# Hybrid encoder layer on eight cores: VectorE's scaled product of the next tile moved ahead of its copy of this tile's transposes in stage 1

**Profile.** The page is one execution under the profiler, slowest core; times in us unless marked ns, Lnnn a source line. Parts: engine busy times, 40 slices in busy tenths (PEclk is TensorE's granted clock), DMA queues, the critical chain, the costliest instruction groups (busy, mean ns, idle before and its releaser), DMA issues.

```text
span 3104.0 us, 49448 instructions; the slowest of 8 cores (3084.0 to 3104.0 us)
## 1 busy us (share of the span) xinstructions
PE 2741.8 (88%) x16357; PEld 1355.7 (44%) x16357; DVE 1348.0 (43%) x1906; ACT 1070.6 (34%) x2097; POOL 600.3 (19%) x700
## 2 busy tenths in 40 slices
PE   5777777764889999898999999999899999999998
PEld 3444445442344444444444444444444444444443
DVE  3656544433453452533525335362343624446242
ACT  4656544333241332413324132241323413234131
POOL 2343233432410121201112011120111201112000
PEclk9999888875799999999999999999999999999999
DMA  7776888776963344243442434424243352433423
GB/s 200 213 222 184 252 249 224 173 188 193 152 156 123 129 129 156 81 130 120 132 154 82 138 113 136 141 96 149 99 135 133 103 166 85 138 120 116 156 76 121
DMA packets 162914, 455.14 MB, mean 147 GB/s; under 512 B 34965, under 2 KB 55725, under 8 KB 161907
## 3 DMA queue, kind: packets, MB, share of 16 engines
q1 hardware_dynamic: 142303, 381.14, 38.2%
q0 software_dynamic: 17200, 59.13, 9.3%
q10 hardware_dynamic: 3168, 11.72, 1.0%
HBM read 400.03 MB, written 96.72 MB: 160 GB/s over the span
## 4 chain that ended last, share of the span: by engine, by line
PE 68%; SPq 2%; issue 2%; DVE 1%; POOL 1%; ACT 1%; another core or an unknown queue 0%; DMA 0%; POOLq 0%; DVEq 0%; ACTq 0%
PE ps L1367 21%; PE ps L1353 19%; PE ps L1309 10%; PE ps L1334 4%; PE ps L1294 3%; PE ps L1323 2%; PE ps L1318 2%; PE ps L1267 2%; SPq L1398 2%; PE ps L1240 2%; PE ps L1260 1%; DVE sb L1548 1%; PE ps L1276 0%; ACT L1484 0%; POOL mT L1652 0%
## 5 line engine op out<-in xcount | busy, mean ns | idle before, releaser
L1367 PE MATMUL ps<-sb,sb 128*128 128x512 bf16 x3072 | 666.9, 379 | 0.4
L1353 PE MATMUL ps<-sb,sb 128*128 128x512 bf16 x2688 | 623.6, 387 | 5.5 <-DMA sb<-wup_bf 5.5
L1367 PEld LDWEIGHTS ps<-sb,sb 128*128 128x128 bf16 x3072 | 299.7, 98 | 365.6 <-issue 5.9
L1555 DVE TENSOR_TENSOR sb<-ps,sb 128x512 f32<-128x512 f32 x192 | 132.5, 691 | 643.7 <-PE ps L1367 567.0
L1353 PEld LDWEIGHTS ps<-sb,sb 128*128 128x128 bf16 x2688 | 265.9, 99 | 333.8 <-issue 32.7
L1606 DVE TENSOR_TENSOR sb<-sb 128x512 bf16<-128x512 f32 x384 | 258.4, 701 | 292.5 <-ACT sb L1525 289.7
L1525 ACT ACTIVATE sb<-ps 128x512 f32<-128x512 f32 x384 | 225.4, 598 | 428.9 <-PE ps L1353 412.9
L1626 POOL TENSOR_TENSOR sb<-sb,sb 128x512 bf16<-128x512 bf16 x184 | 210.2, 1162 | 744.3 <-ACT sb L1475 744.2
L1309 PE MATMUL ps<-sb,sb 128*128 128x512 bf16 x1536 | 348.4, 380 | 0.0
L1652 POOL TENSOR_TENSOR mT<-sb,sb 128x512 bf16<-128x512 f32 x96 | 121.2, 1262 | 1104.5 <-DVE sb L1589 1104.5
L1463 ACT ACTIVATE xn<-sb 128x1024 bf16<-128x1024 f32 x48 | 50.1, 1045 | 636.0 <-DVE sb L1555 636.0
(11 more groups left out here) (124 smaller groups left out, 2712.5 us busy)
## 6 DMA issues: line engine op xcount, KB each, us to landing
sb<-wup_bf SPq DMA_DIRECT2D x192, 512.0 KB, 3.4
sb<-wdn_bf SPq DMA_DIRECT2D x192, 512.0 KB, 3.3
sb<-xsr SPq DMA_DIRECT2D x81, 512.0 KB, 5.1
sb<-xp SPq DMA_DIRECT2D x64, 512.0 KB, 8.3
yp<-sb SPq DMA_DIRECT2D x32, 512.0 KB, 3.1
xnT_scr<-sb SPq DMA_DIRECT2D x48, 256.0 KB, 7.8
sb<-xnT_scr SPq DMA_DIRECT2D x12, 1024.0 KB, 11.4
us<-u_s SPq DMA_DIRECT2D x19, 432.0 KB
```

The lines of the kernel that those rows point to most:

```text
L1353: ins = e.matmul(b.tile[:, :], lhsT=wups[j % 3][:, kt, (f % 2) * 128:(f % 2 + 1) * 128], rhs=xnT[st % 2][:, :, kt, :], start=(kt == 0), st ...
L1367: ins = e.matmul(b.tile[:, :], lhsT=actT[:, i * 4 + f, t * 128:(t + 1) * 128], rhs=wdns[j % 4][:, f, :], start=(i == 0 and f == 0), stop=( ...
L1555: e.tensor_tensor(out=x_, in0=b.tile[:, :], in1=x_, op=ALU.add).then_inc(b.free, 1)
```

**Starting point.**

| | value |
|---|---|
| median of 2 timed runs | 3140.39 us (3112.12 to 3168.65) |
| the profiled execution | 3105.57 us, span 3104.0 us |
| spans of the 8 cores | 3084.0 to 3104.0 us |
| TensorE, VectorE, ScalarE, GpSimd busy | 88%, 43%, 34%, 19% of the span |
| TensorE busy from 60 to 290 us | 174.90 of 230 us |
| TensorE busy from 290 to 690 us | 288.25 of 400 us, granted clock 0.85 |

**Reference program.**

```python
def rms_norm(x, g):
    y = x * lax.rsqrt(jnp.mean(x * x, axis=-1, keepdims=True) + 1e-6)
    return y * g
def mixer_block(h, ...):
    z = rms_norm(h, norm_g) @ w_in             # q | k | v | u | gates
    q, k = rope_partial(q, pos), rope_partial(k, pos)
    a = window_attention(q, k, v, sink) @ w_attn_out
    f = fourier_mix(u) @ w_fourier             # Re FFT2 over rows and over channels of a group
    merged = sigmoid(g_a) * a + sigmoid(g_f) * f
    return merged @ w_out
h = h + mixer_block(h, ...)
h = h + square(relu(rms_norm(h) @ w_up)) @ w_down
return rms_norm(h)[:, 16:]
```

**Modification.** In VectorE's loop of stage 1, the call that makes the normalized tile i+1 moves from the middle of iteration i to its start, ahead of the copy of tile i's transposes. The same instructions with the same operands run; the waits inside each call go with it.

```diff
             for i in range(N + 2):
+                if i + 1 < N:
+                    normalized(i + 1)
                 if i < N:
                     half_transposed(i)
                 fourier(place.get((i, 0), []))
...
                 if i - 2 >= 0:
                     sines(i - 2)
                 fourier(place.get((i, 1), []))
-                if i + 1 < N:
-                    normalized(i + 1)
                 fourier(place.get((i, 2), []))
```

**Effect.** New time over old: 1.0067, so slower.

| | before | after |
|---|---|---|
| median of the timed runs | 3109.21 us (18 runs, 3102.42 to 3559.36) | 3124.03 us (19 runs, 3118.2 to 3566.43) |
| ratio to before | | 1.0067, 95% interval 1.0039 to 1.0095 |
| profiled execution | 3105.57 us, span 3104.0 us | 3125.04 us, span 3123.5 us |
| spans of the 8 cores | 3084.0 to 3104.0 us | 3108.7 to 3123.5 us |

The change makes the kernel 0.67% slower, some 20 us. The ratio leaves out executions in which one die ran disturbed, which make up the long ends of the ranges, and two of the traces further down are read on cores 0 to 3 alone for the same reason.

The account below looks back on a forecast made before the run. In stage 1 a loop of ScalarE's root, its copy of u and TensorE was taken to hold the product; 10 us won against up to 5 and perhaps 5 lost gave zero to 10 us faster: 3108 us, 3085 to 3148.

Parts of the forecast that it names:

- The product gains nothing, as it waits for ScalarE's root: Stage 1, short tiles: most of TensorE's 50 us of waits stay, since VectorE's reciprocal still waits for the same root.
- a wait of 0.7 us behind a tile with q: Stage 1, behind a tile with q: root is early, a 0.7 us wait goes, the next root gives most back.
- The copy of the transposes behind the product: Stage 1, 47 short tiles: 0.69 us copy comes later, next u product starts up to 0.1 us later, at most 5 us lost.
- An earlier free buffer of x: Stage 1 from 300 us on: earlier product frees x's buffer sooner for SyncE and ScalarE, 10 us won.
- The Fourier and rotary copies that come 1.5 us later: Stage 1: copies of Fourier steps and rotary part come about 1.5 us later each iteration, for perhaps 5 us lost.
- The prediction's own way to a slower time: Copy and evacuations behind a late root hold TensorE's banks, 1 us in 99 iterations, near 3205 us; chance of slower 0.04.
- the 50 us of waits that the change aimed at: Stage 1: TensorE's transposes wait for VectorE's normalized product, 47 waits of about 1.1 us; most expected to stay.

**Why the prediction was wrong.**

The prediction was 3108 us, from no change to 10 us faster, with 0.91 on a time within 2%. The kernel became 0.67% slower (interval 0.39 to 0.95%), about 20 us. The median, 3124.03 us, lies within the range that was given, but the direction was missed. The main cause is the order of VectorE's copies out of PSUM in the 32 tiles of the two short sequences (the prompt tiles). The normalized product stands ahead of VectorE's first Fourier copy there, that copy empties a bank that TensorE's next Fourier step needs, and TensorE's waits for such copies grew from 6.2 to 19.4 us. These tiles took some 12.6 of the 20 us: 5 us more idle time of TensorE, and 7.5 us in which the same matmuls kept it busy longer, at a granted clock of 0.835 for 0.849. With the new order in the prompt tiles alone the ratio was 1.0028 (1.0017 to 1.0039); with that one copy put ahead of the product again, it was 1.0003 (0.9986 to 1.0019), and idle and busy time were back within about 1 us. That the longer waits are what lowers the clock in these tiles was not tried by itself.

- **The product gains nothing, as it waits for ScalarE's root: right.** The reciprocal begins 0.11 us behind the root in both kernels, and VectorE's waits for the root rose from 4.1 to 62.4 us (60 to 300 us, mean of the cores). In the long sequence, a tile with k and the three short tiles behind it took 16.2 us before and 16.1 us after, and a tile with k and two short tiles did not become faster (medians). That a wait of 0.7 us behind a tile with q would go and be given back at the next root is also what the trace shows: two waits of 0.73 and 0.83 us became one of 1.8 us.
- **The copy of the transposes behind the product costs at most 0.1 us in a short tile, 5 us in all: wrong in size and kind.** The prediction looked only at the u product that reads the copy. It did not see that the copy also empties the bank of the next tile's second half of transposes, which costs 0.37 us. And it did not see what one long wait does in place of two short ones: TensorE's clock fell to the lower of its two levels, 1.2 GHz, for the u product behind it (3.33 us for 1.89), the granted clock from 60 to 300 us went from 0.985 to 0.933, and groups with two short tiles took 14.6 us for 12.8. With 7 extra matmuls put into the wait the clock was 0.980 and these groups took 13.2 us. The long tiles lost 6.9 us where 5 was the most. In the timed runs this is the smaller part: with the new order in the long tiles alone the ratio was 1.0008 (0.9996 to 1.0020).
- **An earlier free buffer of x is worth 10 us: wrong, and the only gain in the sum.** SyncE did wait less for it, 75.8 us in place of 108.4 (0 to 690 us, mean of the cores). But ScalarE's waits for x went only from 22.8 to 21.8 us (300 to 700 us): of 10 us, at most 1 came. Without this term the prediction's own sum would have been up to 10 us slower.
- **The Fourier and rotary copies that come 1.5 us later cost perhaps 5 us: the right mechanism, mis-sized.** It cost some 12.6 us, and 9.5 us with the order in the prompt tiles alone, and more than half of the 12.6 us is lost clock, which the sum has no term for. The number of waits was to be had from the code: three banks for the Fourier steps, and each step emptied by VectorE or ScalarE in turn. The prediction's own way to a slower time, evacuations that hold TensorE's banks, is in kind what happened in these tiles, with 12.6 us and not 99.

The Trainium skill, in "TensorE: Matmul & The Clock Gate", section "HAM oscillation — how this bites in real kernels", tells of a kernel whose matmuls come in short bursts between waits, so that the array falls back to the slow clock again and again, and the penalty is paid each time. The trace agrees in kind: the total of TensorE's waits from 60 to 300 us fell, from 54.9 to 45.9 us, and yet the long tiles took 7 us more, at a granted clock of 0.933 for 0.985; the waits that were left came in one piece.

What stays open: the sum of the two parts measured alone is 0.36%, and the whole change costs 0.67%. The intervals allow a further part between them, or none. Why groups with three short tiles mostly kept the clock through the same wait of 1.8 us was not tried either. Not all of them did: two that stand behind another group with three took 17.0 us at a granted clock of 0.92, where before they took 16.1 and 16.0 us at full clock.

**What to carry to other kernels.**

Before an instruction is moved ahead on an engine that works in order, list what it will stand in front of, and for each of these who waits for its result and also who waits for the PSUM bank or buffer that it frees: here a product of 1.28 us put ahead of a copy of 0.69 us cost some 12 us in 32 tiles, and the 50 us of waits that the change aimed at gave no time back, since another engine held them. A wait that the profile puts down to the last link of a chain goes away only if the link before it is early; compare the two ends before counting it as gain. When a marker is chosen to compare two orders, take one whose place the change does not move.

**What the runs showed of the hardware that was not expected.**

- A single wait of 1.8 us in place of two of 0.73 and 0.83 us was enough for TensorE's clock to fall to 1.2 GHz, in groups of 13 us in which it waited some 2.6 us altogether; the u product behind it took 3.33 us for 1.89, and 7 extra matmuls (1.67 us) in the wait kept the clock up (0.980 for 0.933 from 60 to 300 us).
- Longer waits of TensorE came with a further cost beside their own length: in the prompt tiles its idle time grew by 5 us and its busy time, with the same matmuls, by 7.5 us, at a granted clock of 0.835 for 0.849.
- Filling a wait where the clock is kept anyway costs time: in the groups with three short tiles, 17.1 us with the extra matmuls for 16.1 without.
